# Eight modulation units move from a joint mix to the wide down projection; the gate's rows are made inside the mix, the flat columns inside the output projection

## The chip, the cores and the metric

One core of a Trainium2 chip. The metric is the device time of one execution in microseconds, taken as the median of several runs; a profiled execution is one run of its own. Engine names: TensorE (PE, with its weight load PEld), VectorE (DVE, letter V in the code), ScalarE (ACT, letter A), GpSimd (POOL, letter G) and SyncE (SP), which issues the loads.

## What is computed

Two transformer blocks of two layers each, in float32, on 256 tokens of width 1024. The second block also carries a context of 256 tokens, and each of its layers is steered by six modulation vectors per stream (tokens and context):

```python
mod_l = split(silu(c) @ ada_w[l] + ada_b[l], 6)      # c: (1, 1024), ada_w[l]: (1024, 6*1024)
mod_c = split(silu(c_ctx) @ ada_w[l] + ada_b[l], 6)
hl = rms_norm(x_lat, norm_g[l, 0]) * (1 + mod_l[1]) + mod_l[0]
...
x_lat = x_lat + mod_l[2] * (mix_l @ w_out[l])
x_lat = x_lat + mod_l[5] * conv_ffn(modulate(x_lat, norm_g[l, 1], mod_l[3], mod_l[4]), ...)
if need_ctx:                                         # layer 0 only
    x_ctx = x_ctx + mod_c[2] * (mix_c @ w_out[l])
    x_ctx = x_ctx + mod_c[5] * conv_ffn(...)
```

In layer 0 of the second block ("2.0" in the code) the mixer is a chunkwise mLSTM of four heads beside a windowed attention of eight heads. The vectors 0, 1, 3, 4 are shifts and scales of norms; 2 and 5 are gates, with which an output is multiplied before it is added to the tokens.

## The kernel before, in words

Each engine has its own program, and they meet at counting semaphores: `done(engine, phase, step)` is the count at which a step is over. The kernel is a list of phases; `phase(name, T, V, A)` gives TensorE's, VectorE's and ScalarE's part, and a `fence` between two phases makes an engine wait for the end of the others' last phase unless it is named in `no_fence`.

**Weights.** All weights come through one ring of three slots of 1 MB (`SLOTS`), in one order, `stream`, which SyncE walks: the load of item u waits until TensorE has read item u - 3 (`("T", "slot", u - SLOTS)`). Most weights are split into a high and a low part so that three matmuls make a product of full precision (`product`, lines 370 to 372): ScalarE writes the high part of half an item (`ahead`, line 357, a ring of `HIGHS` = 4 halves), GpSimd subtracts it from the weight and writes the low part over the slot (`lows_G`, line 364), TensorE takes the half (`take_half`).

**Modulation units.** A modulation vector (layer, idx) is the product of a 1 x 1024 row with a 1024 x 1024 weight. It is cut into four units (`MOD_UNITS`) of 256 rows of the weight, 1 MB each, which take one slot of the ring and need no high and low parts: `mod_unit_T` (line 1667) makes each half of a unit of four matmuls, which put four quarters of the result at four groups of 32 rows of one bank. In the profile a unit is 16 matmul records of `weights,silu_wide`. After the fourth unit VectorE adds the sums to the rows of `mod` (`mod_rows_V`, line 1687), and only then may the next vector use the same bank. Ten vectors are made in phase "2.0 attention" (`LATE_MOD`), 40 units; the two first ones are made earlier.

What is wanted of these rows comes in two forms. For norms TensorE turns them to columns (`mod_flat_T`, line 1695) and VectorE stores them (`mod_flat_V`, lines 1702 and 1707). For gates TensorE spreads them over all 128 partitions (`gates_T`, line 1777, 8 matmuls of 256 columns) and ScalarE copies them to `gate` (`gates_A`, line 1789).

**The mix.** Phase "2.0 attention" runs three generators on each engine, in an order that `both_of` writes out: attention (`att_T`, `att_V`, `att_A`; 16 steps, a head pair and a query tile each, drained over five more), the mLSTM (`mlstm_T` and so on, done before attention is) and the modulation (`late_mod_T`, `late_mod_V`), of which one turn is taken between two half steps of attention. `LATE_TURNS` says how many half units a turn has: 40 turns of two, one unit each. Attention's products of a step are scores (line 931), transposes of the probabilities (line 918) and sums with the values (line 947); the mLSTM's are lines 2067 and 2058. On VectorE and ScalarE a step may have something `aside`: VectorE's sums of squares of the mLSTM rows at steps 13 to 16, ScalarE's high parts of output weights at steps 18 to 20 (`out_high`). GpSimd squares and scales the mLSTM rows meanwhile (`mout_G`), through one buffer. After the last unit TensorE makes the flat columns and transposes the mLSTM rows (`turns_T`, line 860), VectorE and ScalarE split them (lines 2403 and 2408).

**After it.** Phase "2.0 out" (`out_phase`): gates, then the output projection in two column blocks of four weight halves each (`proj_T`), VectorE's residual work. Then the feed-forward of both streams ("wide", four tiles of 128 tokens): up, then down, whose weights come in two column halves, each of 22 blocks of 128 rows, four blocks per item and two in the last (`add_down_halves`). TensorE takes two blocks a time: `f0` = 0, 2 to 20 (`down_T`), 24 products' matmuls each. The first column half uses banks 4 to 7, the second 0 to 3; the gate for it is made at `f0` = 4 of the first.

## Time and profile before

| | before |
|---|---|
| median of 3 runs | 1862.7 us (1860.8 to 1865.5) |
| the profiled execution, its own time | 1864.05 us |
| its span | 1862.2 us |
| mean granted TensorE clock (1 is 2.4 GHz) | 0.979 |
| busy: PE, DVE, ACT, POOL | 1733.7, 734.2, 903.3, 949.3 us |
| phase "2.0 attention", from the first score to the last output row | 854.7 to 1024.5 us |
| output projection of 2.0, first matmul | 1030.2 us |
| read by DMA from HBM | 260.76 MB |

The span is that of the profiled execution on the chip; its own time is longer by what lies around it. Matmuls overlap in the records: of a dense run, the distance between two starts is what one costs, not its duration. A time "busy" of an engine that nobody waits for costs nothing.

### The profile page before, as it was taken

How to read it: one execution, taken by the hardware profiler on the slowest of the kernel's cores; microseconds unless marked ns; L12 is line 12 of the kernel's file. 1: busy time of each engine (PE TensorE's matmuls, PEld its weight loads, DVE VectorE, ACT ScalarE, POOL GpSimd, SP SyncE). 2: the span in 40 equal slices, each digit the busy share in tenths (PEclk: the TensorE clock that was granted, in tenths of full speed). 3: DMA queues.
4: the chain of work that ended last, by engine and by line, in shares of the span. 5: the costliest groups of instructions: out<-in, count | busy, mean ns of one | idle time of the engine just before them, and what ended most of it. 6: DMA issues, size and time to landing. Idle time of an engine off the chain costs nothing.

```text
span 1862.2 us, 25472 instructions
## 1 busy us (share of the span) xinstructions
PE 1733.7 (93%) x9962; PEld 1414.8 (76%) x9962; DVE 734.2 (39%) x1619; ACT 903.3 (49%) x1648; POOL 949.3 (51%) x416
## 2 busy tenths in 40 slices
PE   8899999998799999997885999999999888899998
PEld 6668999776588888885443888888888876678886
DVE  3433231245344454653673143433210453345631
ACT  4655455346467744443442254443421464457762
POOL 4645788675268875341123334444344341248886
PEclk9999999999899999999998999999999999999999
DMA  8326865543156653326677223433232521136654
GB/s 273 103 95 204 255 183 171 191 137 121 56 162 183 199 173 104 113 69 249 227 248 272 68 68 92 110 93 91 90 102 79 125 91 32 38 110 185 181 170 147
DMA packets 264841, 263.46 MB, mean 141 GB/s; under 512 B 11331, under 2 KB 202123, under 8 KB 264595
## 3 DMA queue, kind: packets, MB, share of 16 engines
q1 hardware_dynamic: 264435, 261.25, 45.2%
q8 instruction: 79, 1.29, 0.3%
q10 hardware_dynamic: 288, 0.59, 0.1%
q14 instruction: 39, 0.32, 0.1%
HBM read 260.76 MB, written 1.06 MB: 141 GB/s over the span
## 4 chain that ended last, share of the span: by engine, by line
PE 73%; DVE 11%; ACT 7%; DMA 6%; issue 2%; SPq 1%; POOL 1%; DVEq 0%; ACTq 0%
PE bank L370 17%; PE bank L371 17%; PE bank L372 17%; PE bank L1451 7%; PE bank L1452 4%; DMA weights<-in_ada_w 2%; PE bank L1255 2%; ACT weights_high L357 2%; PE bank L1667 2%; ACT work L1373 1%; PE bank L1225 1%; PE bank L2058 1%; DVE work L1334 1%; DMA weights<-in_hyb_w_in 1%; PE bank L1280 1%
## 5 line engine op out<-in xcount | busy, mean ns | idle before, releaser
L364 POOL TENSOR_TENSOR weights_low<-weights,weights_high 128x1024 fp32r<-128x1024 f32 (+1 forms) x388 | 919.9, 2384 | 772.7 <-ACT weights_high L357 769.0
L357 ACT ACTIVATE weights_high<-weights 128x1024 fp32r<-128x1024 f32 (+1 forms) x388 | 401.2, 1046 | 384.3 <-PE bank L372 118.8
L370 PE MATMUL bank<-weights_high,normed_features_high_low 128*128 128x512 f32 (+4 forms) x752 | 288.2, 383 | 9.7 <-POOL weights_low L364 7.0
L371 PE MATMUL bank<-weights_high,normed_features_high_low 128*128 128x512 f32 (+4 forms) x752 | 273.3, 363 | 0.0
L372 PE MATMUL bank<-weights_low,normed_features_high_low 128*128 128x512 f32 (+4 forms) x752 | 273.2, 363 | 0.0
L1451 PE MATMUL bank<-normed_features_high_low,weights_high 128*128 128x512 f32 x704 | 247.1, 396 | 1.0 <-DVE qk_features L1568 0.4
L370 PE MATMUL bank<-normed_features_high_low,weights_high 128*128 128x256 f32 (+1 forms) x704 | 237.8, 338 | 0.4 <-DVE normed_features_high_low L497 0.2
L371 PE MATMUL bank<-normed_features_high_low,weights_low 128*128 128x256 f32 (+1 forms) x704 | 236.5, 336 | 0.0
L372 PE MATMUL bank<-normed_features_high_low,weights_high 128*128 128x256 f32 (+1 forms) x704 | 236.5, 336 | 0.0
L1452 PE MATMUL bank<-normed_features_high_low,weights_low 128*128 128x256 f32 x704 | 197.3, 280 | 0.0
L370 PE MATMUL bank<-weights_high,hidden_high 128*128 128x512 f32 x440 | 172.9, 393 | 3.4 <-DVE hidden_low_narrow L1529 1.6
L370 PEld LDWEIGHTS bank<-weights_high,normed_features_high_low 128*128 128x128 f32 x752 | 144.5, 192 | 41.1 <-issue 13.4
L372 PE MATMUL bank<-weights_low,hidden_high 128*128 128x512 f32 x440 | 171.3, 389 | 0.0
L372 PEld LDWEIGHTS bank<-weights_low,normed_features_high_low 128*128 128x128 f32 x752 | 144.4, 192 | 21.2
L371 PEld LDWEIGHTS bank<-weights_high,normed_features_high_low 128*128 128x128 f32 x752 | 144.9, 193 | 16.8
L1451 PEld LDWEIGHTS bank<-normed_features_high_low,weights_high 128*128 128x128 f32 x704 | 131.9, 187 | 33.0 <-DVE qk_features L1568 0.7
L370 PEld LDWEIGHTS bank<-normed_features_high_low,weights_high 128*128 128x128 f32 x704 | 133.6, 190 | 17.4 <-issue 3.3
L372 PEld LDWEIGHTS bank<-normed_features_high_low,weights_high 128*128 128x128 f32 x704 | 133.6, 190 | 13.8
L371 PEld LDWEIGHTS bank<-normed_features_high_low,weights_low 128*128 128x128 f32 x704 | 133.6, 190 | 13.5
L1452 PEld LDWEIGHTS bank<-normed_features_high_low,weights_low 128*128 128x128 f32 x704 | 133.0, 189 | 0.0
L371 PE MATMUL bank<-weights_high,hidden_low_narrow 128*128 128x512 f32 x264 | 102.8, 389 | 0.0
L370 PEld LDWEIGHTS bank<-weights_high,hidden_high 128*128 128x128 f32 x440 | 82.6, 188 | 24.1 <-POOL weights_low L364 2.5
(342 smaller groups left out, 2260.0 us busy)
## 6 DMA issues: line engine op xcount, KB each, us to landing
weights<-in_ffn_w_up SPq DMA_DIRECT2D x44, 1024.0 KB, 6.0
weights<-in_ffn_up SPq DMA_DIRECT2D x44, 1024.0 KB, 6.0
weights<-in_ada_w SPq DMA_DIRECT2D x40, 1024.0 KB, 5.6
weights<-in_ffn_w_down SPq DMA_DIRECT2D x20, 1024.0 KB, 5.0
weights<-in_ffn_down SPq DMA_DIRECT2D x20, 1024.0 KB, 5.0
weights<-in_diff_w_qkv SPq DMA_DIRECT2D x12, 1024.0 KB, 5.2
weights<-in_hyb_w_in SPq DMA_DIRECT2D x11, 1024.0 KB, 5.8
weights<-in_odd_w_in SPq DMA_DIRECT2D x9, 1024.0 KB, 5.2
```

The source lines that it names most:

```text
L357: A.eng.activation(high(whigh[:, m % HIGHS, :]), raw(wslot[:, u % SLOTS, :]), ACT.Copy).then_inc(scalar_done, A.one(("A", "high", m)))
L364: G.eng.tensor_tensor(raw(wlow[:, u % SLOTS, :]), raw(wslot[:, u % SLOTS, :]), high(whigh[:, m % HIGHS, :]).bitcast(F32), ALU.subtract).th ...
L370: T.eng.matmul(out_, lh, rh, start=first, stop=False)
L371: T.eng.matmul(out_, ll, rh, start=False, stop=False)
L372: return T.eng.matmul(out_, lh, rl, start=False, stop=last)
L1225: i = T.eng.transpose(psum[way["turn_bank"]][:, at:at + P], way["probs"](buffer(way, q, x), n)[:, c * P:(c + 1) * P], ident)
L1255: i = T.eng.matmul(psum[way["scores"][x]][:, a:b], l, r, start=(m == 0), stop=(m == len(terms) - 1))
L1280: i = T.eng.matmul(psum[way["sum_bank"]][rows_, 0:SEQ], head["v"][c], pt, start=(c == 0), stop=(c == n // P - 1))
L1334: V.eng.tensor_scalar(pb, pb, r[:, x:x + 1], None, ALU.mult).then_inc(vector_done, V.one())
L1451: T.eng.matmul(bank[:, 0:2 * n].rearrange("p (h t) -> p h t", h=2), wh, nTb[:, :, k, lo:lo + n], start=first, stop=False)
L1452: return T.eng.matmul(bank[:, 0:n], wl, nTh[:, k, lo:lo + n], start=False, stop=last)
L1667: i = T.eng.matmul(to[32 * j:32 * j + 32, :], silu_k[:, k, 2 - 2 * layer:34 - 2 * layer], w[:, a, j * MOD_N:(j + 1) * MOD_N], start=(k == ...
```

## The change

- Of the twelve modulation vectors, (1, 2) and (1, 5) leave `LATE_MOD` for a list `DOWN_MOD`. Their eight units go into the weight stream of "2.0 ffn down", one after the item that ends at `f0` = 6, 10, 14 and 18 of each column half, and TensorE runs them there (`down_mod_T`), in bank 0 and in bank 7. VectorE adds their rows ahead of its residual work on either half.
- `LATE_TURNS` becomes a list of 53 turns over which 32 units are spread evenly.
- The gate rows of "2.0 out" are made at the end of the mix, in banks 1, 2, 5 and 6, before the mLSTM rows are transposed; ScalarE copies them there and makes the high parts of two output weight halves after that, not at steps 18 to 20.
- The flat columns are made inside the output projection, after its second weight half; VectorE stores them before its residual work.
- GpSimd squares three tiles of the mLSTM rows at once into three buffers, and VectorE sums them at steps 14, 14, 14 and 15.
- GpSimd's low part waits for the last weight half that TensorE read from the same slot, where a unit stands between (`near`).

```diff
-        LATE_MOD = [(0, i) for i in range(2, 6)] + [(1, i) for i in (0, 1, 3, 2, 4, 5)]
+        LATE_MOD = [(0, i) for i in range(2, 6)] + [(1, i) for i in (0, 1, 3, 4)]
+        DOWN_MOD = [(1, 2), (1, 5)]
+        DOWN_MOD_AT = (6, 10, 14, 18)
...
-        def add_down_halves(ph, w):
+        def add_down_halves(ph, w, mods=()):
...
                     issue.append(("weights", len(stream) - 1))
+                    if mods and f + 2 in DOWN_MOD_AT:
+                        unit = DOWN_MOD_AT.index(f + 2)
+                        down_unit[mods[half], unit] = len(stream)
+                        stream.append((mod_source(*mods[half], unit), mod_view))
+                        issue.append(("weights", len(stream) - 1))
...
                 G.eng.wait_ge(scalar_done, done("A", "high", m))
+                near = [o for o in range(max(0, m - HIGHS + 1), m) if halves[o][0] != u and halves[o][0] % SLOTS == u % SLOTS]
+                if near:
+                    G.eng.wait_ge(tensor_done, done("T", "half", near[-1]))
...
                         elif f == 0 and k == 4:
-                            T.eng.wait_ge(scalar_done, done("A", ph, "gates"))
+                            T.eng.wait_ge(vector_done, done("V", "mod rows", *DOWN_MOD[0]))
...
                     half_read(T, i, m)
+                    if k == 4 and f0 in DOWN_MOD_AT:
+                        down_mod_T(T, ph, half, DOWN_MOD_AT.index(f0))
...
+        DOWN_SUMS = (0, 7)
+
+        def down_mod_T(T, ph, half, unit):
+
+            if unit == 0:
+                T.eng.wait_ge(scalar_done, done("A", ph, "gates") if half == 0 else done("A", ph, "squares", 3))
+            (layer, idx), u = DOWN_MOD[half], down_unit[DOWN_MOD[half], unit]
+            T.eng.wait_ge(slot_full[u % SLOTS], 16 * (u // SLOTS + 1))
+            for a in range(2):
+                i = mod_unit_T(T, layer, unit, mod_view(wslot[:, u % SLOTS, :]), a, psum[DOWN_SUMS[half]][:, 0:MOD_N])
+            i.then_inc(tensor_done, T.one(("T", "slot", u)))
...
-        LATE_TURNS = [2] * 40
+        LATE_TURNS = [2 * ((n + 1) * 32 // 53 - n * 32 // 53) for n in range(53)]
...
             T.eng.wait_ge(vector_done, done("V", "ml", "done"))
+            T.eng.wait_ge(vector_done, done("V", "mod rows", *LATE_MOD[-1]))
+            gates_T(T, "2.0 out", 2, [0, 1], 0, at=MIX_GATES)
+            yield
+
+        MIX_GATES = (1, 2, 5, 6)
+
+        def late_flats_T(T):
+            T.eng.wait_ge(scalar_done, done("A", "2.0 out", "gates"))
             for i, part in enumerate(LATE_FLAT):
                 mod_flat_T(T, *part, late_flat(i))
-            yield
...
-            sq = work[:, 4096:4608]
+            def squares(t):
+                h = row3(t, 0, 512)
+                G.eng.tensor_tensor(mout_squares(t), h, h, ALU.mult).then_inc(gpsimd_done, G.one(("G", ph, "squares", t)))
+            for t in (0, 1, 2):
+                squares(t)
             for t in ALL:
...
+                if t == 2:
+                    G.eng.wait_ge(vector_done, done("V", ph, "sum", 0))
+                    squares(3)
...
+            phase(ph, lambda T: proj_T(T, ph, OUT_CUTS, pieces, 8, {(0, 0, 3): [late_flats_T]}, flats=("V", "mod flat", *LATE_FLAT[-1])),
+                  lambda V: (late_flats_V(V), residual_V(V, ph, parts, True)),
+                  lambda A: ahead_and_squares(A, ph, parts, 4, 8))
...
-        MOUT_AT = (13, 14, 15, 16)
+        MOUT_AT = (14, 14, 14, 15)
...
-            turns_T(T, "2.0 turn2", turns_m, (4, 0, 1, 2), out_done)
+            turns_T(T, "2.0 turn2", turns_m, (4, 0, 1, 2), out_done + [("A", ("A", "2.0 out", "gates"))])
...
-            both_of(att_A(A, ATTN, js + jl, {16: [lambda A: heads_rms_A(A, "mo", TT * MH)], 18: [out_high(1)], 19: [out_high(3)], 20: [out_high(4)]}),
+            both_of(att_A(A, ATTN, js + jl, {16: [lambda A: heads_rms_A(A, "mo", TT * MH)]}),
                     mlstm_A(A, ML), iter(()))
+            gates_A(A, "2.0 out", [0, 1], at=MIX_GATES)
+            out_high(2)(A)
             turn_split_A(A, "2.0 turn2", turns_m, (4, 0, 1, 2))
```

How the order of instructions moves, at two places. First TensorE at the end of the mix, before: the last attention transposes and the last sums (`attention_turned,big` and `big`, 64x256), with units (`silu_wide`) between them; x8 is one unit.

```order
L918 MATMUL bank<-con,head_squares 128x128 x4
L947 MATMUL bank<-attention_turned,big 64x256 x8
L1667 MATMUL bank<-weights,silu_wide 32x256 x8
L918 MATMUL bank<-con,attention_rows 128x128 x4
L1667 MATMUL bank<-weights,silu_wide 32x256 x16
L947 MATMUL bank<-big 64x256 x8
L1667 MATMUL bank<-weights,silu_wide 32x256 x32
L1695 MATMUL bank<-con,mod 128x8 x12
L860 MATMUL bank<-con,big 128x128 x16
L1777 MATMUL bank<-mod,con 128x256 x8
L370 MATMUL bank<-weights_high,normed_features_high_low 128x512
```

The same place in the change (L1695 is now the unit, L930 the transposes, L959 the sums, L1814 the gates, L872 the transposes of the mLSTM rows):

```order
L930 MATMUL bank<-con,head_squares 128x128 x4
L959 MATMUL bank<-attention_turned,big 64x256 x8
L930 MATMUL bank<-con,attention_rows 128x128 x4
L1695 MATMUL bank<-weights,silu_wide 32x256 x8
L959 MATMUL bank<-big 64x256 x8
L1695 MATMUL bank<-weights,silu_wide 32x256 x88
L1814 MATMUL bank<-mod,con 128x256 x8
L872 MATMUL bank<-con,big 128x128 x16
L382 MATMUL bank<-weights_high,normed_features_high_low 128x512
```

Behind attention's last sums stand eleven units where four stood; before those sums stand 21 where 36 stood. The gates have passed the transposes, the flat columns have left. Second, SyncE's loads of the wide down stage in the change, from its fourth item to the start of the second column half (before, they are five items of 128x4x512, one of 128x2x512, and the same again):

```order
L2950 DMA weights<-in_ada_w 128x2x1024
L2950 DMA weights<-in_ffn_down 128x4x512
L2950 DMA weights<-in_ada_w 128x2x1024
L2950 DMA weights<-in_ffn_down 128x2x512
L2950 DMA weights<-in_ffn_down 128x4x512 x2
```

A unit now stands behind each item but the first and the last of a half, so that the three slots reach less far ahead in weights; the short last item of a half has a unit before it.

## Rows read from the trace of the kernel before

**Rows 1.** The page, part 1: busy time of TensorE, share of the span, instructions.

```profile
PE 1733.7 (93%) x9962; PEld 1414.8 (76%) x9962; DVE 734.2 (39%) x1619; ACT 903.3 (49%) x1648; POOL 949.3 (51%) x416
```

**Rows 2.** Chain of waits over the mix: start us, us, what.

```profile
858.87 12.71 DMA weights<-in_ada_w
...
883.21 1.00 PE bank L1667 x16
...
929.60 1.00 PE bank L1667 x16
...
977.21 7.06 DMA weights<-in_ada_w
...
1017.71 2.09 DVE acol L1707
```

**Rows 3.** TensorE's waits, 854 to 1082 us: line, released by, total, times, longest.

```profile
PE bank L1667 <- DMA weights<-in_ada_w: 15.4, 9, 5.1
...
PE bank L1667 <- DVE mod L1687: 6.2, 4, 2.4
```

**Rows 4.** TensorE in order of time: start us, us, engine, line, operation [idle before].

```profile
880.71 2.50 PE L2058 MATMUL bank<-big,work 128*128 128x129 f32 x20 [1.92 <-DVE work L2148]
...
956.46 1.13 PE L931 MATMUL bank<-qk_features 64*128 64x512 f32 x4
...
996.73 1.95 PE L947 MATMUL bank<-big 128*64 128x256 f32 x16
999.32 1.07 PE L1667 MATMUL bank<-weights,silu_wide 128*32 128x256 f32 x16 [0.64 <-DMA weights<-in_ada_w]
...
1007.00 1.07 PE L1667 MATMUL bank<-weights,silu_wide 128*32 128x256 f32 x16 [1.12 <-DMA weights<-in_ada_w]
1008.00 2.85 PE L1695 MATMUL bank<-con,mod 128*128 128x8 f32 x24
...
1024.54 6.00 PE L1777 MATMUL bank<-mod,con 128*128 128x256 f32 x16 [11.89 <-DVE normed_features_high_low L2403]
1030.18 0.58 PE L370 MATMUL bank<-weights_high,normed_features_high_low 128*128 128x512 f32 x1
```

**Rows 5.** ScalarE in order of time, end of the mix.

```profile
1011.67 2.00 ACT L357 ACTIVATE weights_high<-weights 128x1024 fp32r<-128x1024 f32 x2 [18.10 <-DMA weights<-in_w_out]
...
1016.99 2.05 ACT L2408 ACTIVATE normed_features_high_low<-bank 128x512 fp32r<-128x512 f32 x4
1030.71 2.49 ACT L1789 ACTIVATE gate_rows<-bank 128x512 f32<-128x512 f32 x4 [11.67 <-PE bank L1777]
```

**Rows 6.** Stretch in the down stage: busy of PE, PEld, DVE, ACT, POOL; PEclk, DMA.

```profile
1350.00:1400.00 50.00, 50.00 (x218) 40.62 (x217) 5.28 (x8) 12.10 (x17) 23.56 (x10) 1.00 0.28 95
```

**Rows 7.** The page, part 6: modulation loads, KB each, us from issue to landing.

```profile
weights<-in_ada_w SPq DMA_DIRECT2D x40, 1024.0 KB, 5.6
```

**Rows 8.** TensorE in order of time: the gates inside the down stage.

```profile
1336.10 3.62 PE L1777 MATMUL bank<-mod,con 128*128 128x256 f32 x16
```

**Rows 9.** The stretch of the gates before the output, as rows 6.

```profile
1025.00:1031.00 6.00, 6.00 (x19) 4.86 (x19) 0.00 (x0) 0.29 (x1) 0.00 (x0) 0.65 0.00 0
```

**Rows 10.** Down stage in order of time: SyncE, ScalarE twice, GpSimd.

```profile
1373.04 0.37 SPq L2902 DMA_DIRECT2D weights<-in_ffn_down  x1
...
1378.14 2.01 ACT L357 ACTIVATE weights_high<-weights 128x1024 fp32r<-128x1024 f32 x2 [9.52 <-DMA weights<-in_ffn_down]
...
1406.39 1.06 ACT L357 ACTIVATE weights_high<-weights 128x1024 fp32r<-128x1024 f32 x1 [4.49 <-PE bank L372]
...
1379.27 4.75 POOL L364 TENSOR_TENSOR weights_low<-weights,weights_high 128x1024 fp32r<-128x1024 f32 x2 [8.18 <-ACT weights_high L357]
```

**Rows 11.** TensorE in order of time: a modulation unit inside the first dense up stage.

```profile
171.98 0.28 PE L372 MATMUL bank<-normed_features_high_low,weights_high 128*128 128x256 f32 x1
172.19 1.07 PE L1667 MATMUL bank<-work,silu_wide 128*32 128x256 f32 x16
...
173.41 0.28 PE L371 MATMUL bank<-normed_features_high_low,weights_low 128*128 128x256 f32 x1
```

More of the change, by code:

```diff
@@ L699, in first_cut_T, with proj_T @@
                         spread_T(T, normed)
-        def proj_T(T, ph, cuts, pieces, banks, between, normed=None, gates=None, first=0):
+        def proj_T(T, ph, cuts, pieces, banks, between, normed=None, flats=None, first=0):
             for c, (a, b) in list(enumerate(cuts))[first:]:
@@ L713, in proj_T @@
                             T.eng.wait_ge(SEM[o["reader"]], done(o["reader"], ph, "piece", o["n"]))
-                        elif h4 == 0 and bank == 4 and gates is not None:
-                            T.eng.wait_ge(scalar_done, done("A", gates, "gates"))
+                        elif h4 == 0 and bank == 4 and flats is not None:
+                            T.eng.wait_ge(vector_done, done(*flats))
                         elif h4 == 0 and normed is not None:
@@ L1618, in down_T @@
                     half_read(T, i, m)
+                    if k == 4 and f0 in DOWN_MOD_AT:
+                        down_mod_T(T, ph, half, DOWN_MOD_AT.index(f0))
                 T.note(("T", ph, "out", half))
+        DOWN_SUMS = (0, 7)
[7 more added lines that the diff above has]
+            i.then_inc(tensor_done, T.one(("T", "slot", u)))
+            if unit == MOD_UNITS - 1:
+                T.note(("T", "mod sums", layer, idx))
         def ahead_and_squares(A, ph, parts, steps, count):
@@ L1767, in late_mod_V, with late_flats_V, gates_T @@
                 yield
+        def late_flats_V(V):
             for i, part in enumerate(LATE_FLAT):
                 mod_flat_V(V, *part, late_flat(i))
-            yield
-        def gates_T(T, ph, idx, streams, layer, bank=4):
+        def gates_T(T, ph, idx, streams, layer, bank=4, at=None):
             T.eng.wait_ge(vector_done, done("V", "mod rows", layer, idx))
@@ L1776, in gates_T, with gates_A @@
                 for j in range(4):
-                    i = T.eng.matmul(psum[bank + 2 * streams.index(s) + j // 2][:, j % 2 * MOD_N:(j % 2 + 1) * MOD_N], pick(P, 32 * j + 2 * layer + s),
+                    n = 2 * streams.index(s) + j // 2
+                    i = T.eng.matmul(psum[bank + n if at is None else at[n]][:, j % 2 * MOD_N:(j % 2 + 1) * MOD_N], pick(P, 32 * j + 2 * layer + s),
                                      mod_cols(idx), start=True, stop=True)
             i.then_inc(tensor_done, T.one(("T", ph, "gates")))
-        def gates_A(A, ph, streams, up=None, bank=4):
+        def gates_A(A, ph, streams, up=None, bank=4, at=None):
             if up is not None:
@@ L1788, in gates_A @@
                     A.eng.wait_ge(scalar_done, A.n)
-                    A.eng.activation(gate[:, s * D + half * 512:s * D + half * 512 + 512], psum[bank + 2 * streams.index(s) + half][:, :], ACT.Copy).then_inc(scalar_done, A.one(("A", ph, "gates")))
+                    n = 2 * streams.index(s) + half
+                    A.eng.activation(gate[:, s * D + half * 512:s * D + half * 512 + 512], psum[bank + n if at is None else at[n]][:, :], ACT.Copy).then_inc(scalar_done, A.one(("A", ph, "gates")))
         S1 = 3080
@@ L2190, in mout_G @@
                 G.eng.tensor_tensor(hv(h, MD), hv(h, MD), over(rms[:, t * MH:(t + 1) * MH], MH, MD), ALU.mult).then_inc(gpsimd_done, G.one(("G", ph, "out", t)))
+        mout_squares = lambda t: (work[:, 4096:4608], final_g[:, 0:512], final_g[:, 512:1024])[t % 3]
         def mout_sum_V(V, ph, t):
             V.eng.wait_ge(gpsimd_done, done("G", ph, "squares", t))
-            V.eng.tensor_reduce(rms[:, t * MH:(t + 1) * MH], hv(work[:, 4096:4608], MD), AX_X, ALU.add).then_inc(vector_done, V.one(("V", ph, "sum", t)))
+            V.eng.tensor_reduce(rms[:, t * MH:(t + 1) * MH], hv(mout_squares(t), MD), AX_X, ALU.add).then_inc(vector_done, V.one(("V", ph, "sum", t)))
         def mout_inverse_V(V, ph):
@@ L2346, in down_parts, with wide_down_V @@
             return [(("T", ph, "out", half), DOWN_BANKS[ph][k * half + j], t, 512 * half, 512 * half + 512) for half in range(2) for j, t in enumerate(tiles)]
+        def wide_down_V(V, down, tiles):
+            for half in range(2):
+                if half == 0:
+                    mod_rows_V(V, *DOWN_MOD[0], psum[DOWN_SUMS[0]][:, 0:MOD_N])
+                residual_V(V, down, down_parts(down, tiles), True, 4 * half, 4 * half + 4)
+                if half == 0:
+                    mod_rows_V(V, *DOWN_MOD[1], psum[DOWN_SUMS[1]][:, 0:MOD_N])
         def ffn_phases(ph, norm, tiles, layer, block, gate_idx, mixed=None, following=None):
```

27 lines of the change are left out of this document (9 added, 18 removed).

## The prediction

> **What bounds the kernel now.** TensorE is busy 93% of the span [rows 1], so the question is where it is not, and what the moved work costs where it never pauses. I read the page, then the chain of waits over the mix of layer 2.0 (854.7 to 1030.2 us), TensorE's waits and order of time there, and last the wide down stage. In the mix the chain passes through loads: one of 12.71 us early, one of 7.06 us late [rows 2]. TensorE waits 15.4 us there for modulation weights and 6.2 us for VectorE to empty their sums [rows 3]. Attention's last product starts at 996.73 and lasts 1.95 us, four more units follow, the last from 1007.00, one each 2.6 us from 999.32 on [rows 4]. Then comes a hole: the output's matmuls start at 1030.18 after 11.89 us of idleness and 6.00 us of gate products [rows 4]. ScalarE explains it: before closing attention it must prepare an output weight that lands behind all units (18.10 us idle, until 1011.67) [rows 5], and VectorE, waiting for ScalarE, does the flat columns only then, from 1017.71 [rows 2]. The wide down stage has no hole: 50.00 of 50.00 us busy [rows 6].
>
> **The attention body.** I go by the change's order, in times of the trace of before.
> - Start. The fifth unit's load holds TensorE until 871.62 [rows 2]. In the change only four units stand ahead of the first head's sums, and the fifth after them. Without that wait the chain is score, exponent, product with the decay weights, step by step; walked with the durations of the trace it reaches the sums at about 872.3 instead of 880.71 [rows 4]. Gain 8.4.
> - Heads two to four. Four units of 1.0 to 1.05 us on the chain (first 883.21, last 929.60) [rows 2] have no unit in their place any more: 4.1.
> - From the score at 956.46 [rows 4] to attention's end: twelve units before, seven now, 5 x 1.07 = 5.4; waits for loads at 984.31 and 995.73, 1.74 + 2.13 = 3.9 (part of the 15.4); of the waits for VectorE one of 1.8, while the next stays. 11 together; I take 10.8.
>
> Attention then ends at 998.7 - 23.3 = 975.4. Bounds: only the waits for loads that the chain shows go (8.4 and 3.9), 986.4; or each of the 15 units taken out counts, with all waits, 15 x 1.07 + 11.6 + 6.2 = 33.9, giving 964.8. The middle is taken because the chain changes engines every microsecond or two.
>
> **The burst.** The list of turns has 53 entries, but attention hands out only 41, and its last product comes before the end of these. So 21 units stand inside and 11 in one run after attention, where four stood. Three are loaded or on the way. The fourth starts to load when the first is read, 1.07 us on, and lands 5.6 us later [rows 7]; seven more follow 2.6 us apart (7.68 us for three, from 999.32 to 1007.00 [rows 4]); the last takes 1.07: 1.1 + 5.6 + 18.2 + 1.1 = 26.0. Sums end at 1001.4, against 1008.1. At the outer bounds: 990.8 and 1012.4. [...]
>
> **From the sums to the output.** VectorE's addition with its handovers 0.95; gate products 3.62 at the full clock [rows 8] to 6.00 at a granted 0.65 [rows 4, 9], 4.5 taken since TensorE is half busy in the burst; ScalarE's gate rows 2.49 plus a handover of 0.15; its first two weight preparations 2.0, beside which the 16 transposes run; its four splits 2.05 [rows 5]; VectorE's last low part with its handover 0.5. Sum 12.6, so the output starts at 1014.0 instead of 1030.18: **-16.2**. GpSimd's first low part (2.4 us, 1.1 after its high part [rows 10]) is ready before that. The output weights land about 4.6 us behind the last unit, under the gates; without that cover they would be next. GpSimd's earlier squares and the three reductions at step 14 cost nothing: GpSimd's output rows are needed only after the burst, which covers them by over 10 us.
>
> **Flat columns.** Twelve small matmuls move into the output phase, where TensorE is dense: 2.85 us for them with what surrounds them [rows 4], **+2.7** (they cost nothing before, in the hole's shadow; bounds 0 and 2.85). VectorE's evacuation, some 5 us from 1017.71 [rows 2], lies beside the first column block of 4 x 5.4 us; if it grew past that, the fifth bank's first product would wait.
>
> **The down stage.** Eight units enter a stage without holes. In an equally dense stage the matmul before such a unit starts at 171.98 and the second one behind it at 173.41 [rows 11]: 1.43 us, of which two matmuls at the stage's pace of 0.12 take 0.24. A unit costs 1.19, eight of them **+9.5**. The two additions of VectorE sit ahead of its residual work and the 5.55 us of the last weight half covers them. The new wait of the second half's first product for VectorE is covered by the same.
>
> The ring of three slots costs more. At the half's border the load order is now weights 16 to 19, unit, weights 20 and 21, weights of the next half. The last may be issued only when weights 16 to 19 have been read, and TensorE needs it after one unit and one weight half: 1.19 + 5.55 (1.06 busy, 4.49 idle of ScalarE per half [rows 10]) = 6.74 us. Load 5.1 (issued 1373.04, ScalarE starts 1378.14), 1.13 until GpSimd starts (1379.27), 2.4 its own: 8.7 [rows 10]. TensorE waits 2.0: **+2.0**. Before, the same load had 16.6 us. [...] At four other places a weight load is issued 1.1 us behind a unit's; landing second, at 5.6 + 2.6 after the unit's issue, it is ready at 11.7 against 12.3 needed. Taken as nothing; bound 2 us. The redundant-looking wait of GpSimd on TensorE's earlier half is implied by the load that fills the slot: nothing. The next projection's first load shifts by a slot as well, but 12 us of normalization cover it.
>
> **Sum.** -16.2 + 2.7 + 9.5 + 2.0 = -2.0 us. Against the profiled execution's 1864.05 us that is 1862.0; the median of the runs is 1862.7, which gives **1860.7**. A measurement of this kernel tells 0.3% (5.6 us) from no change, and this is under it.
>
> **Rivals.**
> - A, faster by over 0.3%. The body shrinks further: attention ends before 971.8, since each engine waits for TensorE in turn (ScalarE's and VectorE's idle time there is released by it), or the border's stall is smaller. At the bound, 964.8, the sum is -10.6 more than mine: 1850.1. For it: the chain of before runs through TensorE and loads half the time. Against: from 950 on VectorE's own rows fill the chain. Chance 0.30.
> - B, slower. TensorE's waits in the body were cover for the ScalarE-VectorE chain, so taking units out gives back only the two loads. Attention ends at 986.4, and the burst, which does not shrink, carries it to 1012.4, later than the old end. +9.0: 1871.7. It decides from an attention end after 983.0. Against: on the chain units stand directly ahead of scores and sums. Chance 0.12.
> - C, the ring. If the load behind a unit lands 0.8 us later than I set, all four places stall by 0.3 to 0.8 us: 1862 to 1864. No change either way; chance 0.08, in the middle.
> - D, it does not do what it says. It says all steps, and the order shows 21 units inside and 11 behind. That is in the sum already; a real spread would end at about 976 and save the burst.
>
> **Numbers.** Forecast with C, between -5.6 and +5.6 us: 0.58. Faster 0.30, slower 0.12. The unknowns: attention end -10.6 to +11, burst -2.5 to +2 (up to 3 us per load), gates -0.9 to +1.5, flats -2.7 to 0, ring -0.7 to +2. A sum with all at one end is unlikely; 1852 to 1868 leaves out a tenth on either side.
>
> **What would show it.** In the changed profile: no ScalarE wait near 18 us for output weights; attention's last product near 975 and eleven units about 2.6 us apart after it; first output matmul near 1014; eight units of 1.0 us in the down stage, each leaving no hole except one of about 2 us at the border, released by GpSimd's low part. It is wrong if attention ends after 984 or before 970, if the burst is not paced by loads, or if holes appear at more than that one place of the down stage.

## The result and the profile after

| | before | the change |
|---|---|---|
| median | 1860.3 us (1858.1 to 1866.3, 8 runs) | 1871.5 us (1869.7 to 1880.0, 8 runs) |
| ratio, 95% interval | | 1.0063 [1.0043, 1.0083] |
| span of the profiled execution | 1862.2 us | 1869.6 us |
| mean granted TensorE clock | 0.979 | 0.976 |

The change is 0.6% slower. The forecast was 1860.7 us, its range ended at 1868: it was wrong, and the time is near that of rival B (1871.7), in part by luck, as said below. Where the span went, stage by stage (marks read in TensorE's order of time; the last mark is ScalarE's first square of the finished rows; the forecast column is the column of before with the prediction's terms):

| stage, us | before | forecast | after |
|---|---|---|---|
| start to the mix's first score | 854.7 | 854.7 | 853.4 |
| first score to attention's end | 144.0 | 120.7 | 128.9 |
| attention's end to the last sums | 9.4 | 26.0 | 29.5 |
| last sums to the output's first matmul | 22.1 | 12.6 | 13.6 |
| that to the gates in the down stage | 305.9 | 308.6 | 310.2 |
| those to the end of the down stage | 116.1 | 127.6 | 127.9 |
| the rest | 410.0 | 410.0 | 406.2 |
| sum | 1862.2 | 1860.2 | 1869.7 |

The rest is not put down to the change: it is 405.6 to 410.3 us in all the kernels of this study. From 1600 to 1650 us the profiled execution before had a granted clock of 0.94, the one after 1.00; with it the spans differ by 7.4 us, the medians by 11.2. Below, a time "after the first score" is counted from the start of that kernel's first score, so that kernels compare.

TensorE is as busy as before [rows 1]. The page, part 1, of the change:

```profile
PE 1743.1 (93%) x9962; PEld 1415.7 (76%) x9962; DVE 734.3 (39%) x1619; ACT 902.8 (48%) x1648; POOL 947.9 (51%) x416
```

TensorE in order of time, in the mix of the change [rows 4]; in brackets its idle time before, and what ended it:

```profile
871.76 2.54 PE L2096 MATMUL bank<-big,work 128*128 128x129 f32 x14 [1.92 <-DVE work L2186]
...
945.79 1.13 PE L943 MATMUL bank<-qk_features 64*128 64x512 f32 x4
...
977.68 1.18 PE L1695 MATMUL bank<-weights,silu_wide 128*32 128x256 f32 x16 [2.10 <-DVE mod L1715]
978.79 3.47 PE L959 MATMUL bank<-big 128*64 128x256 f32 x16
982.20 3.15 PE L1695 MATMUL bank<-weights,silu_wide 128*32 128x256 f32 x48
988.86 1.94 PE L1695 MATMUL bank<-weights,silu_wide 128*32 128x256 f32 x16 [3.52 <-DMA weights<-in_ada_w]
991.38 1.93 PE L1695 MATMUL bank<-weights,silu_wide 128*32 128x256 f32 x16 [0.59 <-DMA weights<-in_ada_w]
995.03 1.93 PE L1695 MATMUL bank<-weights,silu_wide 128*32 128x256 f32 x16 [1.71 <-DMA weights<-in_ada_w]
...
1009.84 1.93 PE L1695 MATMUL bank<-weights,silu_wide 128*32 128x256 f32 x16 [0.58 <-DMA weights<-in_ada_w]
1012.36 5.51 PE L1814 MATMUL bank<-mod,con 128*128 128x256 f32 x16 [0.59 <-DVE mod L1715]
1020.54 1.94 PE L872 MATMUL bank<-con,big 128*128 128x128 f32 x16 [2.66 <-ACT gate_rows L1827]
1025.35 0.50 PE L382 MATMUL bank<-weights_high,normed_features_high_low 128*128 128x512 f32 x1 [2.87 <-DVE normed_features_high_low L2447]
```

Attention ends at 982.26 (978.79 + 3.47). Three units stand ready (x48), then eight come one by one, each behind a load: from 988.86 to 1009.84 in seven intervals, 3.0 us each. No load is waited for inside attention any more. TensorE's waits there, 854 to 1026 us [rows 3]:

```profile
PE bank L1695 <- DMA weights<-in_ada_w: 10.9, 8, 3.5
PE bank L2105 <- DVE work L2186: 7.0, 5, 2.3
PE bank L2096 <- DVE work L2186: 4.2, 4, 1.9
PE bank L2105 <- DVE st L2153: 2.9, 1, 2.9
```

The eight waits for weights are the burst's eight; the others are for VectorE. The chain of waits says the same. It has no load between the first score and 984.19, and then almost nothing else [rows 2]:

```profile
978.86 3.40 PE bank L959 x16
982.27 1.91 PE bank L1695 x32
...
984.19 7.15 DMA weights<-in_ada_w
...
991.38 1.98 PE bank L1695 x16
...
993.38 7.14 DMA weights<-in_ada_w
```

ScalarE's wait of 18.10 us for output weights [rows 5] is gone, as foreseen; its wait now ends with the gates:

```profile
1017.91 2.48 ACT L1827 ACTIVATE gate_rows<-bank 128x512 f32<-128x512 f32 x4 [35.22 <-PE bank L1814]
```

Stretches of the change: attention, the burst, its way to the output, the first output matmuls (columns as in [rows 6]: busy PE, PEld, DVE, ACT, POOL; granted clock, DMA share, GB/s):

```profile
853.40:982.30 128.90, 101.15 (x789) 56.79 (x792) 81.51 (x243) 63.72 (x192) 26.12 (x22) 0.93 0.57 185
...
982.00:1012.00 30.00, 18.68 (x180) 6.13 (x176) 1.44 (x4) 0.38 (x1) 0.00 (x0) 0.61 0.93 331
1012.00:1026.00 14.00, 8.11 (x35) 6.57 (x36) 2.75 (x5) 6.85 (x12) 4.58 (x2) 0.86 0.42 155
1026.00:1031.00 5.00, 5.00 (x17) 3.93 (x16) 0.00 (x0) 1.48 (x2) 4.51 (x3) 0.66 0.00 0
```

The DMA engines work at 0.57 in attention and at 0.93 in the burst: loads that could have run beside attention run alone. In the burst TensorE is idle for over a third of the time, and the granted clock, 0.93 in attention, falls to 0.61, near the lower of its two levels (1.2 of 2.4 GHz); a unit takes 1.93 us instead of 1.07.

The down stage, TensorE in order of time: one of eight units, at 1350.23, and the one hole, at the border of the column halves.

```profile
1350.23 1.07 PE L1695 MATMUL bank<-weights,silu_wide 128*32 128x256 f32 x16
...
1393.48 0.39 PE L384 MATMUL bank<-weights_low,hidden_high 128*128 128x512 f32 x1
1395.79 0.50 PE L382 MATMUL bank<-weights_high,hidden_high 128*128 128x512 f32 x1 [1.92 <-POOL weights_low L376]
```

### The profile page after: what moved, and what is told of

It is laid out like the page before. It is cut to its first block, busy times and chain, and to the rows that moved or that the text cites. A ratio compares the mean times of both kernels' runs of the same rounds, so it can differ in the third digit from the quotient of the medians.

```text
span 1869.6 us, 25479 instructions
## 1 busy us (share of the span) xinstructions
PE 1743.1 (93%) x9962; PEld 1415.7 (76%) x9962; DVE 734.3 (39%) x1619; ACT 902.8 (48%) x1648; POOL 947.9 (51%) x416
## 4 chain that ended last, share of the span: by engine, by line
PE 78%; DVE 7%; ACT 7%; DMA 5%; issue 2%; POOL 1%; SPq 1%; ACTq 0%; DVEq 0%; POOLq 0%
PE bank L382 18%; PE bank L383 17%; PE bank L384 17%; PE bank L1463 8%; PE bank L1464 4%; PE bank L1695 2%; PE bank L1267 2%; ACT weights_high L366 2%; ACT work L1385 1%; PE bank L1237 1%; DMA weights<-in_ada_w 1%; PE bank L2096 1%; DVE work L1346 1%; PE bank L1292 1%; PE bank L597 1%
```

## The experiments

Eleven kernels ran. Theory: the change is right in its parts and loses by its 53 turns. Only 36 turns stand before attention's last sums, and they hold 21 of the 32 units (32/53 of 36), so that eleven units meet their loads in a burst. Rivals: the down stage costs more than forecast; the clock that falls in the burst is what costs; or attention with fewer units is bound by something else, so that nothing is to be had from moving units.

**1. The burst alone taken away.** 32 units over 36 turns, all inside attention.

```diff
-        LATE_TURNS = [2 * ((n + 1) * 32 // 53 - n * 32 // 53) for n in range(53)]
+        LATE_TURNS = [2 * ((n + 1) * 32 // 36 - n * 32 // 36) for n in range(36)]
```

> The change with one edit: the 32 units are spread over 36 turns, which all come before attention's last sums, not over 53. Theory (the burst of 11 units behind attention is where the change loses: 29.5 us of which TensorE works 18.7 at half clock): no burst; attention ends 5 to 12 us later than in the change, because 11 more units of 1.07 us stand inside it, and the sums end there. First output matmul about 18 us earlier than in the change, time about 1853.5 us, ratio to before about 0.996. Rival (the mix is bound by the 32 MB of loads or by the units wherever they stand): attention ends some 25 us later and at most 4 us are gained, 1867 to 1871.

Measured: 1852.9 us, ratio 0.9961 [0.9943, 0.9979], so 18.6 us below the change and 0.4% faster than before. In the profiled execution, at 1858.7 us one of the longer of the twelve, attention ends 141.4 us after the first score, later than in the change (128.9), but no unit follows: the output starts at 152.8 instead of 172.0. One line of numbers decides whether the same change gains or loses. Its chain, though, is held by loads again, 21 us of 141:

```profile
859.05 13.22 DMA weights<-in_ada_w
...
982.02 7.85 DMA weights<-in_ada_w
```

**2. The down units undone.** All 40 units in the mix in 40 turns as before, four of them behind attention; gates and flat columns where the change puts them.

```diff
-        LATE_MOD = [(0, i) for i in range(2, 6)] + [(1, i) for i in (0, 1, 3, 4)]
+        LATE_MOD = [(0, i) for i in range(2, 6)] + [(1, i) for i in (0, 1, 3, 2, 4, 5)]
...
-        LATE_TURNS = [2 * ((n + 1) * 32 // 53 - n * 32 // 53) for n in range(53)]
+        LATE_TURNS = [2] * 40
```

> The change without its move to the down stage: all 40 units in the mix in 40 turns as before, gates inside the mix, flat columns inside the output projection. Theory (the reorder of gates and flats is worth what the profile shows behind the sums, 22.1 to 13.6 us, less 2.7 to 4.3 us for the flats): 4 to 6 us faster than before, about 1855 us; no slow burst, four units as before. Rival (the gain behind the sums came only because the burst left time for everything else): no change against before, 1859 to 1861.

Measured: 1859.6 us, ratio 0.9994 [0.9984, 1.0003]: nothing that can be told from before. The marks show the gain and where it went. The last sums end at 155.2 (153.4 before) and the output starts at 168.6 (175.5 before), 6.9 us earlier; from there to the gates of the down stage it takes 310.2 us instead of 305.9. The new order of gates and flat columns saves 8.8 us between sums and output and pays 4.3 inside the output; attention itself ended 2.4 us later than before (146.4).

**3. The down units left out.** The change without its eight down units: the two vectors keep only their bias, so this kernel leaves a part of the computation out.

> The change with the eight units of the down stage left out (the two vectors keep only their bias, so this part is not computed). Theory (eight units at 1.19 us and one stall of 2 us at the border of the halves): 11 to 12 us faster than the change, about 1860 us. Rival (other weight loads of the down stage are late too, or the units are partly hidden): more than 14 or less than 8 us faster.

Measured: 1862.8 us, ratio 1.0009 [0.9997, 1.0020], 8.7 us below the change. In its profile the stretch from the down gates to the end of the stage is 116.1 us, against 127.9: 11.8 us, of which the medians return 8.7; their intervals (0.2% each) allow both. The forecast 11.5 stands.

**4. The clock in the burst.** Six idle matmuls (recorded as x12) behind each unit of the burst.

```diff
                         i.then_inc(tensor_done, T.one(("T", "slot", u)))
+                        if n // 2 >= 21:
+                            if n // 2 == 21:
+                                T.eng.wait_ge(vector_done, done("V", "ml", "done"))
+                            warm_T(T, QK, 6)
```

> The change with six idle 128x128 matmuls behind each of the 11 units of the burst, so that TensorE's clock stays up. Theory (half clock is a part of the burst's cost, since each slot is released 0.9 us later): granted clock near 1.0 in the burst, 2.6 to 2.8 us a unit in place of 3.0, gates 3.6 in place of 5.5 us, output matmuls at full pace from the start: 4 to 6 us faster than the change, about 1866 us. Rival (the loads pace the burst whatever the clock): burst still 29 us, only gates and output gain, 2 to 3 us.

Measured: 1870.6 us, ratio 1.0054 [1.0034, 1.0073]. The burst's stretch at nearly the full clock:

```profile
980.00:1009.60 29.60, 27.36 (x303) 18.80 (x299) 1.27 (x3) 0.38 (x1) 0.00 (x0) 0.99 0.95 344
```

And TensorE at its end:

```profile
1006.01 1.07 PE L1695 MATMUL bank<-weights,silu_wide 128*32 128x256 f32 x16 [1.36 <-DMA weights<-in_ada_w]
1007.01 1.60 PE L449 MATMUL bank<-con 128*128 128x128 f32 x12
1008.58 1.07 PE L1695 MATMUL bank<-weights,silu_wide 128*32 128x256 f32 x16
1009.58 1.60 PE L449 MATMUL bank<-con 128*128 128x128 f32 x12
1011.02 3.62 PE L1818 MATMUL bank<-mod,con 128*128 128x256 f32 x16
```

The units last 1.07 instead of 1.93, the gates 3.62 instead of 5.51, and yet the last unit starts 27.8 us after the first (980.74 to 1008.58), as in the change (982.20 to 1009.84, 27.6). The loads set the burst's length; the clock follows from it, and sets only its last unit and the gates behind it. The medians differ by 0.9 us, which their intervals do not tell from nothing. The output's first matmuls are slow even so, 0.63 us each (the granted clock of 1022.2 to 1024.6 is 0.50), since TensorE idles again between gates and output:

```profile
1022.11 0.79 PE L382 MATMUL bank<-weights_high,normed_features_high_low 128*128 128x512 f32 x1 [1.97 <-DVE normed_features_high_low L2451]
1022.70 0.63 PE L383 MATMUL bank<-weights_high,normed_features_high_low 128*128 128x512 f32 x1
```

**5. All 40 units, no burst.** As experiment 2, with 40 units over 36 turns.

```diff
+        LATE_TURNS = [2 * ((n + 1) * 40 // 36 - n * 40 // 36) for n in range(36)]
```

> All 40 units stay in the mix (none in the down stage), now dealt over 36 turns so that none is left for a burst behind attention; the gates stay in the mix and the flat columns in the output. Theory (a unit on attention's path costs its own 1.1 us, one in the burst 2.2 to 3.0 us because there each waits for its load): attention ends at 146.4 + 4 x 1.1 = 150.8 us after the mix's first score (36 units inside gave 146.4), the output starts 11.4 us later as with 32 units over 36 turns, so at 162.2 against 168.6 with four units behind; time 6.4 us below that version's 1859.6: about 1853, ratio 0.996. Rival (40 MB of loads in 146 us already bind, so units inside wait for their loads as in the kernel before): attention ends at 155 or later, output at 167 or later, 1858 to 1860, ratio 0.999.

Measured: 1862.0 us, ratio 1.0006 [0.9994, 1.0018]. The rival is right: attention ends at 156.6, output at 167.7. TensorE's waits from 854 to 1025 us:

```profile
PE bank L1693 <- DMA weights<-in_ada_w: 12.0, 6, 5.5
PE bank L1693 <- DVE mod L1713: 8.5, 3, 4.6
```

And its whole attention:

```profile
854.30:1010.90 156.60, 121.41 (x1090) 64.98 (x1089) 84.02 (x248) 63.20 (x192) 26.16 (x22) 0.90 0.80 275
```

Whichever way 40 units are dealt, their sums end between 153 and 156 us after the first score (153.4 before, 155.2 in experiment 2, 154.0 here). Moving eight away and spreading the others brings this to 138. So the move itself does pay, 9.0 us between the medians of experiments 5 and 1.

**6 and 7. The flat columns in a hole.** TensorE waits 2.66 us for ScalarE's copies of the gates. The columns are made there, ahead of the transposes and in bank 3, and the output has none; once with 40 units (experiment 5) and once with 32 (experiment 1).

```diff
+            for i, part in enumerate(LATE_FLAT):
+                mod_flat_T(T, *part, late_flat(i))
             yield
...
-            phase(ph, lambda T: proj_T(T, ph, OUT_CUTS, pieces, 8, {(0, 0, 3): [late_flats_T]}, flats=("V", "mod flat", *LATE_FLAT[-1])),
+            phase(ph, lambda T: proj_T(T, ph, OUT_CUTS, pieces, 8, {}, flats=("V", "mod flat", *LATE_FLAT[-1])),
```

> The version before it (40 units over 36 turns, none in the down stage), and the flat columns made in the hole in which TensorE waits for ScalarE's copies of the gates, ahead of the transposes, instead of inside the output. Theory: the output phase loses its 2.7 us of flat matmuls and up to 1.5 us of matmuls at half clock around them, nothing is added in the hole, which is 2.7 us long: 2.7 to 4 us below the version without it, about 1850, ratio 0.994. Rival (the columns push the transposes out by their own 2.7 us): no difference between the two.

> Eight units in the down stage, 32 over 36 turns inside attention (1852.9 us, ratio 0.996), and the flat columns made in the hole of ScalarE's gate copies instead of inside the output. Theory: 2.7 to 4 us below that, about 1849.5, ratio 0.994. Rival: the columns push the transposes out, no difference. Against the version with all 40 units in the mix: if a unit costs 1.1 us inside attention and 1.2 to 1.5 in the down stage with its border stall, the version with none in the down stage is equal or up to 2 us faster; if it costs more inside, this one is.

Measured: 1859.6 us, ratio 0.9993 [0.9980, 1.0007], 2.4 below experiment 5; and 1851.2 us, ratio 0.9950 [0.9936, 0.9963], 1.7 below experiment 1. By the marks of either pair, gates to first output matmul grows by 0.9 to 1.2 us (11.5 to 12.4, 11.2 to 12.4), output to down gates shrinks from 313.1 and 311.8 to 307.4. The shrinkage is not all the columns': in the profiles of experiments 1 and 5 the granted clock is 0.83 for another 10 us inside the output (1017 to 1027 and 1032 to 1042), where experiments 2 and 10 and the change, with the same order, have 310.2 us. In the medians the intervals of the pairs overlap, so a gain of some 2 us is probable and not shown by the times alone. TensorE in the hole, experiment 7:

```profile
992.39 3.72 PE L1817 MATMUL bank<-mod,con 128*128 128x256 f32 x16
995.94 2.74 PE L1723 MATMUL bank<-con,mod 128*128 128x8 f32 x24
998.77 1.94 PE L872 MATMUL bank<-con,big 128*128 128x128 f32 x16
1004.82 0.79 PE L382 MATMUL bank<-weights_high,normed_features_high_low 128*128 128x512 f32 x1 [4.10 <-DVE normed_features_high_low L2450]
```

Experiment 7 has the lowest median of the study, 0.5% below before. Up to attention's end TensorE has the same order in it and in experiment 1, and yet attention ends at 137.7 here and at 141.4 there, 1.9 us of it in the same two loads on the chain (12.18 and 6.99 us here): where loads are waited for, single profiles differ by some 4 us. Where they are not, they differ less: experiments 3 and 4 have the change's mix, and attention ends at 130.2 and 128.9.

**8. Attention almost without units.** Two early ones inside, 30 behind.

```diff
+        LATE_TURNS = [0, 2, 2] + [0] * 35 + [2] * 30
```

> The change with only 2 of the 32 units inside attention, both early, and 30 in one run behind it. It measures two things. (1) What attention needs almost without units: if each unit costs its own 1.1 us down to none, attention ends at 128.9 - 19 x 1.1 = 108 us after the mix's first score (rival: VectorE and ScalarE bound it by themselves from some point on, 115 to 120). (2) The burst's pace over 30 loads: if loads of 1 MB pace it at 3.0 us each, 27 of them take 81 us and the run about 88; if at the 2.6 us that I had used, 70 and 77. Output starts near 108 + 88 + 13 = 209 us after the first score against 172.0 in the change, so the whole is about 37 us longer than the change, 1908 us (rival: 1895 to 1915).

Measured: one run, 1928.5 us, outside the expected range, in the main because attention is 17 us longer than expected. Attention ends at 124.7, later than even the rival had it: 19 units fewer than in the change give 4.2 us. TensorE's longest groups of waits in this attention, and the whole of it:

```profile
PE bank L2105 <- DVE work L2186: 13.2, 7, 3.3
PE bank L930 <- DVE attention_rows L996: 4.9, 3, 1.8
PE bank L2096 <- DVE work L2186: 4.5, 3, 2.5
```

```profile
853.50:978.20 124.70, 88.66 (x485) 53.47 (x488) 80.55 (x238) 63.70 (x193) 26.07 (x22) 0.85 0.11 34
```

TensorE is idle for 36 us and waits for VectorE above all; no load runs after its first stretch (a DMA share of 0.11 in the whole). How much of the 124.7 is owed to the lower clock (0.85 against 0.93 in the change) was not tried apart. The second part came out as forecast. Of the 30 units behind attention the last 27 start one by one, 26 of them after a wait for their load, the first at 984.49 and the last at 1063.65: 26 intervals of 3.04 us. The stretch of it:

```profile
984.00:1064.00 80.00, 48.32 (x420) 15.46 (x424) 2.55 (x6) 0.00 (x0) 0.00 (x0) 0.57 0.97 351
```

**9. Products without loads.** The change, with 11 of the 21 inner units followed by a twin: the same weights against columns of zeros, which adds nothing to the sums.

```diff
+        def twin_T(T, unit, w):
+            for a in range(2):
+                for j in range(4):
+                    T.eng.matmul(late_sums[32 * j:32 * j + 30, :], silu_k[:, 2 * unit + a, 4:34], w[:, a, j * MOD_N:(j + 1) * MOD_N],
+                                 start=False, stop=False)
...
                     i = mod_unit_T(T, layer, unit, mod_view(wslot[:, u % SLOTS, :]), a, late_sums)
+                    if a == 0 and n // 2 in TWINS:
+                        twin_T(T, unit, mod_view(wslot[:, u % SLOTS, :]))
```

> The change, and 11 of its 21 units inside attention are followed by a twin: the same products of the same weights against columns of zeros, so TensorE has the work of 32 units in attention and only 21 loads behind it; the burst of 11 stays. The length of attention so far: 124.7 us with 2 units, 128.9 with 21, 141.4 and 137.7 with 32 (two kernels), 146.4 with 36, 156.6 and 157.0 with 40. Theory (up to 21 units the pauses that VectorE and ScalarE impose take a unit in; beyond it the loads bind, whose waits were 19 to 21 us of the chain with 32 units): attention ends at 129 to 133 us after the first score, the time is 0 to 4 us above the change's 1871.5. Rival (TensorE's own time binds beyond 21): it ends at 138 to 141, time 1881.

Measured: 1872.6 us, ratio 1.0082 [1.0056, 1.0108]. Attention ends at 131.7: eleven more units of TensorE work cost 2.8 us, a quarter of a microsecond each, though each takes 1.07. (Kernels with one and the same mix differ by 1.3 us, as said, so the quarter is good to about 0.1.) Its attention:

```profile
853.60:985.20 131.60, 107.14 (x965) 60.65 (x968) 80.69 (x243) 63.91 (x192) 26.13 (x22) 0.96 0.53 178
```

TensorE is busy 6.0 us longer than in the change's attention, at a granted clock of 0.96 instead of 0.93.

**10. 32 loads, 40 units of work.** Experiment 1 with a twin behind every fourth unit.

> 32 units over 36 turns, no burst, eight units in the down stage (1852.9 us), and every fourth unit followed by a twin without a load: the TensorE work of 40 units, 32 loads. Theory (the kernel with 40 units over 36 turns is late by its eight more loads, not by its eight more products): attention ends at 138 to 146 us, output starts near 152 to 157, time 1853 to 1858. Rival (the products bind): attention ends at 150 to 156, as with 40 real units, time 1862 to 1868.

Measured: 1852.8 us, ratio 0.9967 [0.9950, 0.9985], as experiment 1. Attention ends at 139.2. With the same number of products, but with all 40 of them real units (experiment 5), it ends at 156.6. What makes 40 units late is their eight more loads or the additions of two more vectors by VectorE, for which TensorE waits 8.5 us there; the two were not tried apart. It is not TensorE's work.

**11. The loads waited for less.** Experiment 7, dealt slower at first.

```diff
+        LATE_TURNS = [2 * ((n + 1) * 32 // 53 - n * 32 // 53) for n in range(8)] + [2 * ((n + 1) * 28 // 31 - n * 28 // 31) for n in range(31)]
```

> The version with 32 units and the flat columns in the hole of the gates (1851.2 us, ratio 0.9950), with the units dealt otherwise: 4 in the first 8 turns as in the change, whose first head's sums waited for no load (871.8 on the trace), then 28 over 31 turns, 39 in all and so still without a burst. The chain of the version before it waits 13.2 us for a load at the start and 7.9 us late. Theory (both waits come from dealing units faster than 3.0 us per load): attention ends at 133 to 135 us instead of 137.7, time about 3 us less, 1848, ratio 0.9933. Rival (the loads are as late at the end as before, or the units after the last recurrent step fall behind attention): 137 to 140 us, no difference, 1850 to 1853.

Measured: 1854.0 us, ratio 0.9972 [0.9960, 0.9984]: slower than experiment 7 by 2.8, a microsecond above the rival's range, with intervals that just touch. The early wait for a load is gone from the chain, but attention ends at 137.2 as there (137.7), and three units are left behind it, the last ending at 142.4: the deal has 39 turns, and 36 stand before attention's last sums. On the chain:

```profile
979.04 6.21 DMA weights<-in_ada_w
...
986.92 6.99 DMA weights<-in_ada_w
```

The wait moved to the end. A slower start that still fits 36 turns was not tried, so how much of the loss is owed to the three units stays open.

## Why the prediction was wrong

The step that failed is the attention body: the prediction took units and their waits out of the chain at their own duration, 23.3 us, and 15.1 came. The attention lengths together (us after the first score; each is one profiled execution):

| kernel | units of work in attention | loads in it | attention's end | last sums end |
|---|---|---|---|---|
| experiment 8 | 2 | 2 | 124.7 | 212.1 |
| the change | 21 | 21 | 128.9 | 158.4 |
| experiment 4 | 21 | 21 | 128.9 | 157.7 |
| experiment 3 | 21 | 21 | 130.2 | 159.6 |
| experiment 9 | 32 | 21 | 131.7 | 160.5 |
| experiment 11 | 29 | 29 | 137.2 | 142.4 |
| experiment 7 | 32 | 32 | 137.7 | 135.2 |
| experiment 10 | 40 | 32 | 139.2 | 137.3 |
| experiment 1 | 32 | 32 | 141.4 | 137.8 |
| before | 36 | 36 | 144.0 | 153.4 |
| experiment 2 | 36 | 36 | 146.4 | 155.2 |
| experiment 5 | 40 | 40 | 156.6 | 154.0 |
| experiment 6 | 40 | 40 | 157.0 | 154.6 |

- **The attention body, -23.3: failed.** Measured -15.1. Piece by piece, "Start" was nearly right (7.7 for 8.4: first sums at 871.76, 18.4 after the score; before 26.0). "Heads two to four" gave 1.7 for 4.1, and "From the score at 956.46" 5.8 for 10.8. Both steps priced a unit on the chain at its own duration and let the chain end earlier by it. Experiments 8 and 9 refute that price: where loads don't bind, a unit costs 0.2 to 0.25 us (4.2 / 19, 2.8 / 11), whatever it does to the clock included, since most of it falls into pauses that VectorE and ScalarE impose anyway. Adding up the chain's pieces over attention, before has 26.8 us of loads and some 49 of VectorE and ScalarE, the change none and some 59; TensorE's share is about 62 in both, though seven units fewer stand on the chain. So the loads' 26.8 us went, and a part of them came back as waits for VectorE and ScalarE. This is rival B's argument in its own words (TensorE's waits "were cover for the ScalarE-VectorE chain"), and it had 0.12. Its numbers: attention's end at 986.4 and sums at 1012.4; in times of before the change had 983.5 and 1013.0. That its time is met within 0.2 us is luck: its attention ends 2.9 us too late, its burst is 3.5 too short, it has nothing of the 2.9 us that gates, output and down stage took beyond their terms, and the median of before, on which it stands, came out 2.4 us lower with more runs. Two of the four loads on the chain of before, the second reaching beyond attention's end (998.68):

```profile
990.49 5.20 DMA weights<-in_ada_w
...
996.86 7.49 DMA weights<-in_ada_w
```

- **The burst, 26.0: failed by a size.** Measured 29.5. The mechanism, one load after another, was right, and the fourth unit came where it was set (988.86, 6.7 after the burst's start for 1.1 + 5.6). The interval of 2.6 us was taken from three intervals that happened to be short; over experiment 8's 26 intervals it is 3.04, over the change's seven 3.0. That is 2.8 of the 3.5 us; the rest is the last unit at the lower clock, 1.93 for 1.07. The prediction had the figure "up to 3 us per load" among its bounds and gave it the range's edge. From issue to landing these loads of SyncE's took 5.6 us in the kernel before and 5.5 in the change, as medians. The Trainium skill ("DMA: Bandwidth & Descriptors", Anatomy of one DMA — SWDGE (gpsimd) path) gives 2.0 us plus the bytes at 436 GB/s, an estimate of 4.4 us for 1 MB, for a DMA that GpSimd issues; no load here is issued by GpSimd, so no run here shows it, and it prices neither the load nor the pace of this burst.
- **From the sums to the output, 12.6: right but for the gates.** Measured 13.6: gates 5.51 where 4.5 was taken; at the full clock of experiment 4 they took 3.62 and the way 12.5.
- **Flat columns, +2.7: right for them, short for the stage.** The output stage grew by 4.3. Experiment 9, the change with more work in attention, tells the parts: there the first output matmuls run at the full clock (0.39 us each), and the stage takes 308.6 us, 2.7 over before, which is the columns. The other 1.6 is the first output matmuls, at a granted 0.66 in the change (0.63 us each). Before, the gates ran at that clock [rows 9] and the output behind them at the full one (1.00 from 1031 to 1036 us); the prediction moved the gates and forgot who comes next after the idle stretch. Experiment 2, which has this term without down units, gains nothing over before partly because of it. Experiment 9's first output matmuls:

```profile
1028.92 0.50 PE L382 MATMUL bank<-weights_high,normed_features_high_low 128*128 128x512 f32 x1 [1.41 <-DVE normed_features_high_low L2457]
1029.26 0.39 PE L383 MATMUL bank<-weights_high,normed_features_high_low 128*128 128x512 f32 x1
```

- **The down stage, +9.5 and +2.0: right.** Measured 11.8 (in the other kernels with these eight units 11.6 to 13.4; the long ones have a lower clock behind the same hole, 0.93 over 26 us in experiments 1, 4, 7 and 11, where the change has 1.00). The unit takes 1.07 and delays what follows as forecast, there is no hole but the one at the border, 1.92 us long: issued 1387.17, ScalarE starts 1392.23, GpSimd 1393.37, TensorE 1395.79, 8.6 us from issue to use where 8.7 was forecast. Rival C's further stalls did not come.
- **Rival D** said a real spread would end at about 976, which is 121 us after the first score. Experiments 1 and 7 are that spread and end at 141 and 138. But it saves the burst, and this is worth more.
- **The sum.** Body 8.2 short, burst 3.5, gates 1.0, output 1.6, down 0.3: 14.6 us in one direction. (The spans differ from the forecast by 9.5, since the start and the rest of the program, which the change doesn't touch, took 5.1 less than before.) The prediction called a sum with all at one end unlikely, as if its terms were independent. Some are not: gates, first output matmuls and the burst's last unit all pay for the clock that falls while TensorE waits. Body and burst failed for different reasons, one by VectorE and ScalarE, the other by the pace of loads, and that they err the same way is not explained by anything here.

## What to carry to other kernels

When work with its own load is taken off a busy stretch, ask what its load costs and what its arithmetic costs apart: here 1.07 us of TensorE cost 0.25, while eight more units with their loads and additions made attention 15 to 19 us longer, some 2 us each, once the loads bound. Deal such work so that none is left behind the work that covers its loads, and count the turns that stand before the end of that work: 53 entries where 36 turns do made a gain of 0.4% a loss of 0.6%. A pace taken from three intervals is not a mean, where single intervals go from 2.5 to 4.0 us. And ask who runs next behind a stretch in which TensorE idles: before it was the gates that ran at the lower clock, in the change the gates and the first output matmuls, in experiment 4 the latter alone, in experiment 9 the gates alone (6.68 us).

## What was not expected of the hardware

- Loads of 1 MB issued back to back with three slots arrive every 3.04 us over 27 units (experiment 8: 351 GB/s at a DMA share of 0.97), and unevenly: in the change's burst the intervals are 2.5, 3.7, 2.9, 2.6, 4.0, 2.7 and 2.5 us.
- With extra matmuls inside a stretch of short pauses the granted clock was 0.96 instead of 0.93, and eleven twins of 1.07 us, 11.8 us in all, made TensorE's busy time only 6.0 us longer. That the clock paid the difference is likely and was not tried apart.
